# A fourth row buffer for the expert gather during the V stage

### What does this kernel compute?

```python
def _peer(h, wq, k1, k2, u_tab, v_tab):
    ...
    e = jnp.take_along_axis(i1, ci // PEER_TOPK, axis=-1) * PEER_NKEYS + jnp.take_along_axis(i2, ci % PEER_TOPK, axis=-1)
    g = jax.nn.softmax(cs, axis=-1)
    ...
    def block(args):
        hb, eb, gb = args
        act = jax.nn.gelu(jnp.einsum('tkd,td->tk', u_tab[eb], hb))
        return jnp.einsum('tk,tkd->td', gb * act, v_tab[eb])
    ...
def _layer(x, conv_state, gla_state, ...):
    ...
    x = x + merged @ w_mix_out
    x = x + _peer(_rmsnorm(x, norm2_g), peer_wq, peer_k1, peer_k2, peer_u, peer_v)
```

### What does the change do?

A fifth buffer, numbered 4, joins the ring. It lies in `BIG` at columns 4096 to 6143, over blocks 17 to 25 of `H`. It is used from row 540 on, beside the three others; its first fill waits until TensorE has finished V's block 25. Row 540 is one of the V rows of the third gathered tile; the last tile has 128 rows.

```diff
+MORE_ROWS = 540
...
-        ring = [part_of(RING, 0, D), part_of(RING, D, D), part_of(RING, 2 * D, D), part_of(BIG, WR + 5 * D, D)]
+        ring = [part_of(RING, 0, D), part_of(RING, D, D), part_of(RING, 2 * D, D), part_of(BIG, WR + 5 * D, D),
+                part_of(BIG, 2 * D, D)]
...
-        row_loaded = [signal(f"row_loaded{i}") for i in range(4)]
+        row_loaded = [signal(f"row_loaded{i}") for i in range(5)]
...
-        row_in, row_loads = {}, [0] * 4
+        row_in, row_loads = {}, [0] * 5
         for m in range(len(row_list)):
-            free = (0, 1, 2, 3) if m < FOUR_ROWS else (0, 1, 2)
+            free = (0, 1, 2, 3) if m < FOUR_ROWS else (0, 1, 2) if m < MORE_ROWS else (0, 1, 2, 4)
...
                 s = row_slot[m]
+                if s == 4 and last is None:
+                    pool.wait_ge(*v_half.at((3 * D - 1) // ND, 1))
```

### Where does the old version spend its time?

How to read it: one execution, slowest core, us unless ns; L and a number is a source line. 1 busy time by engine, 2 the same in 40 slices (tenths; PEclk the granted TensorE clock), 3 DMA queues, 4 the chain that set the end, 5 groups by cost and what they waited for, 6 DMA issues and landing times.

```text
span 4539.7 us, 50687 instructions
## 1 busy us (share of the span) xinstructions
PE 4406.3 (97%) x20466; PEld 3690.6 (81%) x20466; DVE 2653.2 (58%) x4333; ACT 555.3 (12%) x1398; POOL 995.1 (22%) x755
## 2 busy tenths in 40 slices
PE   8999999999999999999999899999799999999997
PEld 7888888888777676667776679989799998999996
DVE  4334510016688787766665688775676754555555
ACT  1111110001211111110000010010243300000000
POOL 1000000000022213024443332333333322132221
PEclk9999999999999999999999999999899999999998
DMA  4444444454479779779999789999999999999997
GB/s 167 134 142 141 169 151 149 154 204 176 151 273 367 295 279 381 236 290 397 387 389 399 318 325 359 392 369 405 375 381 382 383 384 385 388 400 423 422 424 272
DMA packets 269932, 1387.06 MB, mean 306 GB/s; under 512 B 46977, under 2 KB 53377, under 8 KB 141586
## 3 DMA queue, kind: packets, MB, share of 16 engines
q1 hardware_dynamic: 170098, 663.77, 39.9%
q0 software_dynamic: 99600, 720.05, 39.5%
HBM read 1341.95 MB, written 40.29 MB: 304 GB/s over the span
## 4 chain that ended last, share of the span: by engine, by line
PE 64%; DMA 21%; DVE 10%; issue 4%; POOL 1%; ACT 0%; POOLq 0%; DVEq 0%; SPq 0%; ACTq 0%
PE ps L426 39%; PE ps L781 11%; DMA RING<-in_peer_v,X 6%; DMA RING<-in_peer_u,X 5%; PE ps L601 5%; DMA RING<-in_peer_v,table 5%; DMA RING<-in_peer_u,table 4%; DVE CUR L1022 3%; DVE RING L1014 3%; PE ps L668 2%; PE pm L489 1%; PE ps L792 1%; POOL RING L2134 1%; PE ps L551 1%; DMA BIG<-in_peer_v,table 1%
## 5 line engine op out<-in xcount | busy, mean ns | idle before, releaser
L426 PE MATMUL ps<-X,BIG 128*128 128x320 f32 (+1 forms) x5632 | 1407.5, 412 | 4.2 <-DVE X L1507 4.2
L426 PEld LDWEIGHTS ps<-X,BIG 128*128 128x128 f32 x5632 | 1075.7, 192 | 319.4 <-issue 17.6
L1022 DVE SCALAR_TENSOR_TENSOR CUR<-RING,wexp,CUR 128x2048 f32<-128x2048 f32 x304 | 714.7, 2351 | 357.9 <-DMA RING<-in_peer_v,table 211.9
L781 PE MATMUL ps<-X,RA 128*128 128x240 f32 x4096 | 846.8, 367 | 13.4 <-ACT BIG L2001 10.1
L1014 DVE CUSTOM_DVE_ANT_0 RING<-RING,CUR 128x2048 f32<-128x2048 f32 x286 | 652.7, 2291 | 320.1 <-DMA RING<-in_peer_u,table 201.7
L781 PEld LDWEIGHTS ps<-X,RA 128*128 128x128 f32 x4096 | 774.4, 191 | 69.3 <-ACT BIG L2001 12.2
L2134 POOL DMA_INDIRECT RING<-in_peer_v,table x224 | 328.5, 1467 | 890.4 <-DVE CUR L1022 724.3
L426 PE MATMUL ps<-BIG 128*128 128x256 f32 (+1 forms) x2048 | 503.7, 407 | 12.7 <-DVE BIG L1493 10.5
L2134 POOL DMA_INDIRECT RING<-in_peer_u,table x222 | 341.1, 1536 | 793.7 <-DVE hidden L1014 501.9
L426 PEld LDWEIGHTS ps<-BIG 128*128 128x128 f32 x2048 | 389.5, 191 | 122.3 <-DVE BIG L1493 12.0
L801 PE MATMUL pm<-BIG,RA 128*128 128x240 f32 x1568 | 334.0, 366 | 2.0 <-DVE BIG L1552 1.3
(11 more groups left out here) (326 smaller groups left out, 3372.8 us busy)
## 6 DMA issues: line engine op xcount, KB each, us to landing
BIG<-in_w_in_b SPq DMA_DIRECT2D x128, 1024.0 KB, 5.8
RA<-in_uT SPq DMA_DIRECT2D x256, 512.0 KB, 7.9
RA<-in_peer_v SPq DMA_DIRECT2D x146, 512.0 KB, 11.8
BIG<-in_peer_v SPq DMA_DIRECT2D x110, 512.0 KB, 12.3
BIG<-in_w_gb_b SPq DMA_DIRECT2D x32, 1024.0 KB, 5.5
BIG<-in_w_ga_b SPq DMA_DIRECT2D x32, 1024.0 KB, 5.2
BIG<-in_w_gla_o_b SPq DMA_DIRECT2D x32, 1024.0 KB, 7.2
BIG<-in_w_mix_b SPq DMA_DIRECT2D x32, 1024.0 KB, 7.5
```

The lines of the kernel that those rows point to most:

```text
L426: last = pe.matmul(bank[:, 0:n], w(k, j * P, P), src[:, k, 0:n], start=(k == 0), stop=(k == kt - 1))
L781: last = pe.matmul(bank[:, 0:ND], half_slot[slot_of[m]][:, k % 8, :], h2T[1][:, k, 0:ND], start=(k == 0), stop=(k == KT - 1))
L1022: row_used.on(dve.scalar_tensor_tensor(out=cur[0:n, :], in0=row, scalar=wexp[0:n, par, k:k + 1], in1=cur[0:n, :], op0=ALU.mult, op1=ALU.ad ...
```

### How long did it take before?

| what | value |
|---|---|
| time, median of 3 (lowest to highest) | 4534.34 us (4527.28 to 4546.77) |
| profiled execution: its time, its span | 4541.38 us, 4539.7 us |
| TensorE busy | 4406.3 us (97%) |
| VectorE busy | 2653.2 us (58%) |
| GpSimd busy | 995.1 us (22%) |
| HBM traffic over the span | 304 GB/s |
| V stage: first V product, last merge of gathered rows | 3660.87 us, 4507.19 us |
| first row fetch of the last gathered tile | 3963.18 us |

### Did it help?

The edit cost 0.81% of the run time.

| | before | after |
|---|---|---|
| time, median of 6 runs each | 4535.77 us | 4569.88 us (4567.12 to 4579.27) |
| span of the profiled execution | 4539.7 us | 4568.6 us |
| last gathered tile: end of its final scaling | 4514.8 us | 4460.2 us |
| TensorE: end of the V products ahead of the first norm sums | 4497.7 us | 4546.8 us |

The ratio is 1.0081, with a 95% interval from 1.0069 to 1.0093: the kernel became slower by some 34 us. The gather did get faster, by 54.6 us, and it no longer sets the end. TensorE's V products end 49.1 us later, and they set it now. Of those 49.1 us the 18.44 us in which TensorE used to stand before the norm sums come off, and the first norm sums run 1.5 us shorter; 29 us are left, which is the difference of the spans (28.9 us). The medians differ by 34 us, since the profiled execution of before lay above its median.

What follows compares the result with a forecast made beforehand. The gather was taken to set the end, limited by a nearly full DMA, TensorE 18.44 us behind. Up to 14 us from filled dips and up to 4 us from one row ahead, taken as 12: 4522 us, between 4512 and 4542.

Steps and rivals of the forecast that it cites:

- the transfers, not the buffers, are the limit: Near the end, slices stand at 420 to 427 GB/s, mean 417, with DMA share 1.02 and TensorE 100% busy.
- a deeper queue can only fill the few dips: If all 7 GB/s between mean and 424 go to the rows, the last tile's 128 rows save 14 us.
- Rows are already queued nearly all the time and TensorE doesn't wait: Argument against V's halves losing DMA share when the fourth buffer queues more rows; slower by over 0.5% got 0.13.
- 12 us saved by the gather: Last tile: 14 us from filled dips, up to 4 us from one more row ahead, not all dips filled.
- The ceiling of 20 us: At the end: a faster gather returns at most TensorE's 18.4 us stand, perhaps 1.5 us from warm norm matmuls; 0.44%.
- The strongest way to slower: About 170 V halves left, each 0.3 us late: TensorE ends 50 us later, about 4565 us; slower by over 0.5% 0.13.
- The rows' landing time: With the fourth buffer, gathered rows' landing times should grow from 9.0 us to about 12.

### Why was the prediction wrong?

**The main cause.** The fourth row buffer made the gather (GpSimd's fetches of expert rows into a ring of buffers) take DMA bandwidth from the V loads that feed TensorE (halves of V's blocks, 512 KB each). From 4100 to 4400 us the rows went from 262 to 282 GB/s and V's loads from 160 to 141, of an unchanged total of 424, and TensorE made 12.5% fewer matmuls (434 in 100 us in place of 496). V's products ended 49.1 us later; with the 18.4 us that TensorE no longer stands for the gather, and 1.5 us of shorter norm sums, 29 us of loss are left between the two profiled executions (34 us between the medians). That the share follows the packets is shown in two ways. After the change the two queues moved exactly as many packets, 11634 each, the rows' of 8 KB and V's of 4 KB. And with the four buffers kept and V loaded in 8 KB packets, like the rows, in place of 4 KB, TensorE's matmuls were back at 496 and the time at 4531.73 us, against 4569.88 us for the change and 4532.73 us for the kernel before, run beside it.

**The step that failed.** The prediction saw a full DMA, 420 to 427 GB/s, and concluded that "the transfers, not the buffers, are the limit", so that "a deeper queue can only fill the few dips". A full DMA says that the sum of the two streams can't grow. It doesn't say that one of them can't grow at the other's cost. V took what TensorE used, 160 GB/s, and the rows took as much as three buffers could ask for, which came to nearly the rest. The buffers did limit the rows: the time per row was a row's landing time and some 3.3 us of hand-off to the next fetch, divided by the number of buffers, in four kernels with three or four of them (3.3 us is fitted; the chain of waits before shows 3.2). The fourth buffer raised the rows' rate by 20 GB/s, and V lost 19.

**"Rows are already queued nearly all the time and TensorE doesn't wait."** With this the prediction set aside the way to slower that came true. The second half was right for the kernel before. In the first the prediction took what "nearly" leaves over for nothing, and the trace before could have told its size. In 300 us the rows' queue moved 10775 packets and V's 13218. Where two queues take turns by packet, as the equal counts after the change bear out, one that moved fewer had nothing to send at some turns, here a tenth of all. A fourth row in flight fills those turns: the rows' packets rose by 8%, to 11634, and V's fell by 12%, to 11634.

**The sum.** The forecast was 12 us saved by the gather, 4522 us in all, from 4512 to 4542. The gather in fact ended 54.6 us earlier. The ceiling of 20 us on what a faster gather may give back counted on TensorE's own end staying where it was, and that moved 49.1 us.

**The strongest way to slower** was named rightly: V's halves lose their share of a saturated DMA, about 4565 us. It was measured at 4569.88. It was given a chance of 0.13, because of the wrong step above. That its price came out so near is luck in part. It was 50 us from 0.3 us, a guess, for each of about 170 V halves. Measured, a half came every 3.70 us from 4100 to 4400 us (81 in 300 us) in place of 3.24, 0.46 us late, and only while four rows were in flight; the V stage's 56.6 us of growth are some 123 halves at that rate, an estimate. A lateness that was too small and a count that was too large nearly made up for each other.

**What was right.** The rows' landing time was expected to grow from 9.0 to about 12 us; it became 11.6.

**Three rivals that fell.** The new buffer's place next to the activations does no harm: three buffers with one of them there took 4535.43 us, and TensorE made its 496 matmuls. More V loads ahead (twelve halves for eight) didn't help: V moved the same 42.35 MB in 300 us, its halves landed in 38.7 us for 26.0, and the kernel took 4585.21 us. And large V packets alone are no gain: with three row buffers they took 4570.91 us. V was then served in full, but a row landed in 9.7 us for 8.8, and the ring of three fetched a row every 4.29 us for 4.05.

**Left open.** A kernel that uses the fourth buffer for the last rows only, so that V lives on what it has ahead, wasn't tried; nor were smaller row packets. Whether a turn is one packet or a group of them can't be told from the counts: a row's transfer and a V half's have equally many packets, so both give the same split. The edit that made V's packets large also made its transfers half as many, and no run separates the two.

### What carries over to other kernels?

When the DMA is full, one more buffer for one stream is paid for by another stream; ask which, and whether that one feeds the engine that sets the end. Read it ahead of the change from the packets and packet sizes of the two queues: here the one with fewer packets still had turns to claim, and with both backlogged the bytes split as the packet sizes did, two to one. If the starved stream can't be made smaller, give it packets as large as its neighbour's before giving it more buffers: more loads ahead didn't repair a share that was too small. Larger packets have their price for the neighbour too: with three row buffers they made the gather late, and the kernel took 4570.91 us.

### What did the runs show of the hardware?

The even split is sharp: 11634 packets on each queue in 300 us with eight V halves ahead, and 11631 and 11632 with twelve, over two streams issued in quite different ways, GpSimd's indirect fetches and SyncE's plain loads. The DMA's ceiling with these streams stayed between 422 and 426 GB/s in the five kernels that filled it, whichever stream was favoured. And with V in large packets and three row buffers a row took longer to land although the DMA wasn't full any more: 9.7 us for 8.8, at 405 GB/s.
